# Attention and GLA of a prompt tile emitted in turns, with separate PSUM banks

### What is the reference?

```python
proj = rmsnorm(x) @ w_in                       # q,k,v of A | q,k,v,r of B | decay | ga, gb
# branch A, per 64-frame chunk and head
p = softmax(q @ k_band.T * 64**-0.5 + bias)    # this chunk and the 8 before it
oa = p @ v_band
# branch B, per 64-frame chunk and head
b = cumsum(log_sigmoid(dlr @ w_decay_up + b_decay) / 16)
o = tril(q*exp(b) @ (k*exp(-b)).T) @ v + (q*exp(b)) @ S
S = exp(b_last) * S + (k*exp(b_last - b)).T @ v
ob = rmsnorm(o) * silu(r)
mix = sigmoid(ga) * (oa @ w_proj_a) + sigmoid(gb) * (ob @ w_proj_b)
x = x + rmsnorm(mix @ w_out)
x = x + rmsnorm((silu(h @ w_ffn_gate) * (h @ w_ffn_up)) @ w_ffn_down)   # h = rmsnorm(x)
```

### What does the change do?

Attention and GLA of a tile become generators that stop after each piece; a loop takes one piece of each in turn until both are used up, tile by tile. GLA in the prompt groups gets banks 0, 1, 4 and 6, attention uses 2, 3 and 5 for all heads. The sample group and its banks stay as they were.

```diff
-    def gla_tile(t, c, state_only, sample=False):
+    def gla_tile(t, c, state_only, sample=False, bk=None):
+        bk = bk or {"la": 2, "laT": 3, "c": 4, "at": 5, "st": 6}
+        B_la, B_laT, B_c, B_at, B_st = bk["la"], bk["laT"], bk["c"], bk["at"], bk["st"]
...
         A("act", lambda e: e.activation(out=la_neg[:], in_=la_neg[:], func=AF.Ln, bias=1.0), reads=["la_neg"], writes=["la_neg"])
+        yield
...
               reads=["kbt", "ec", "cm%d" % c], writes=["khat%d" % i])
+        yield
...
         A("act", lambda e: e.activation(out=eb[:], in_=bneg[:], func=AF.Exp, scale=-1.0 / 16), reads=["bneg"], writes=["eb"])
+        yield
...
                   reads=["qtl"], writes=["qz%d" % i])
+            yield
...
+              reads=["ps%d" % B_at, "cm%d" % c], writes=["attn_sb"])
+            yield
...
             state_update(0)
             skeys.append((Sbf[par[0]], "Sbf%d" % par[0]))
+        yield
         for hp in range(2):
...
                   reads=["tmpf", "rbs"], writes=["ob_tok"])
+            yield
         if not sample:
             skeys.pop()
             state_update(1)
             skeys.pop()
+        yield
         transpose_to(ob_tok, "ob_tok", 8, obT, "obT", tok0)

     def attn_prompt_tile(t, a):
...
-            bA, bB = (2, 3) if par == 0 else (0, 1)
+            bA, bB = 2, 3
...
-            pb = 5 if h < 4 else 6
+            pb = 5
...
         for h in range(8):
             scores(h)
+            yield
             pv(h)
+            yield
         transpose_to(oa_tok, "oa_tok", 4, oaT, "oaT", tok0)
...
         if kind == "prompt":
+            ibk = {"la": 0, "laT": 1, "c": 4, "at": 6, "st": 6}
             for t in range(ntiles):
-                attn_prompt_tile(t, a0 + t)
-            for t in range(ntiles):
-                gla_tile(t, 64, False)
+                gens = [attn_prompt_tile(t, a0 + t), gla_tile(t, 64, False, bk=ibk)]
+                while gens:
+                    for g_ in list(gens):
+                        try:
+                            next(g_)
+                        except StopIteration:
+                            gens.remove(g_)
```

More of the change, by code:

```diff
@@ L515, in transpose_to @@
           reads=["pst"], writes=[dstkey])
-    def gla_tile(t, c, state_only, sample=False):
+    def gla_tile(t, c, state_only, sample=False, bk=None):
+        bk = bk or {"la": 2, "laT": 3, "c": 4, "at": 5, "st": 6}
+        B_la, B_laT, B_c, B_at, B_st = bk["la"], bk["laT"], bk["c"], bk["at"], bk["st"]
         nch = 128 // c
         tok0 = t * 128
-        A("pe", lambda e: e.matmul(ps[2][:, :], lhsT=dlrT[0:32, tok0:tok0 + 128], rhs=wup_sb[0:32, :], start=True, stop=True),
-          reads=["dlrT", "wup"], writes=["ps2"])
-        A("act", lambda e: e.activation(out=la_neg[:], in_=ps[2][:, :], func=AF.Exp, scale=-1.0), reads=["ps2"], writes=["la_neg"])
+        A("pe", lambda e: e.matmul(ps[B_la][:, :], lhsT=dlrT[0:32, tok0:tok0 + 128], rhs=wup_sb[0:32, :], start=True, stop=True),
+          reads=["dlrT", "wup"], writes=["ps%d" % B_la])
+        A("act", lambda e: e.activation(out=la_neg[:], in_=ps[B_la][:, :], func=AF.Exp, scale=-1.0), reads=["ps%d" % B_la], writes=["la_neg"])
         A("act", lambda e: e.activation(out=la_neg[:], in_=la_neg[:], func=AF.Ln, bias=1.0), reads=["la_neg"], writes=["la_neg"])
-        A("pe", lambda e: e.matmul(ps[4][:, :], lhsT=mask_UT(c), rhs=la_neg[:], start=True, stop=True),
-          reads=["la_neg", "cm%d" % c], writes=["ps4"])
-        A("act", lambda e: e.activation(out=ec[:], in_=ps[4][:, :], func=AF.Exp, scale=-1.0 / 16), reads=["ps4"], writes=["ec"])
+        yield
+        A("pe", lambda e: e.matmul(ps[B_c][:, :], lhsT=mask_UT(c), rhs=la_neg[:], start=True, stop=True),
+          reads=["la_neg", "cm%d" % c], writes=["ps%d" % B_c])
+        A("act", lambda e: e.activation(out=ec[:], in_=ps[B_c][:, :], func=AF.Exp, scale=-1.0 / 16), reads=["ps%d" % B_c], writes=["ec"])
         for i in range(nch):
@@ L530, in gla_tile @@
               reads=["kbt", "ec", "cm%d" % c], writes=["khat%d" % i])
+        yield
         for h in range(4):
-            A("pe", lambda e, h=h: e.matmul(ps[3][:, h * 128:(h + 1) * 128], lhsT=wup_sb[0:32, h * 128:(h + 1) * 128],
+            A("pe", lambda e, h=h: e.matmul(ps[B_laT][:, h * 128:(h + 1) * 128], lhsT=wup_sb[0:32, h * 128:(h + 1) * 128],
                                             rhs=dlrT[0:32, tok0:tok0 + 128], start=True, stop=True),
-              reads=["dlrT", "wup"], writes=["ps3"])
-        A("act", lambda e: e.activation(out=laT_neg[:], in_=ps[3][:, :], func=AF.Exp, scale=-1.0), reads=["ps3"], writes=["laT_neg"])
+              reads=["dlrT", "wup"], writes=["ps%d" % B_laT])
+        A("act", lambda e: e.activation(out=laT_neg[:], in_=ps[B_laT][:, :], func=AF.Exp, scale=-1.0), reads=["ps%d" % B_laT], writes=["laT_neg"])
         A("act", lambda e: e.activation(out=laT_neg[:], in_=laT_neg[:], func=AF.Ln, bias=1.0), reads=["laT_neg"], writes=["laT_neg"])
@@ L551, in gla_tile @@
                   reads=["qtl"], writes=["qz%d" % i])
+            yield
             for h in range(4):
[L553 to L556, removed]
+                A("pe", lambda e, h=h: e.matmul(ps[B_at][:, h * 128:(h + 1) * 128], lhsT=ktl[:, h, :], rhs=qtl[:, h, :], start=True, stop=True),
+                  reads=["ktl", "qtl"], writes=["ps%d" % B_at])
+            A("dve", lambda e: e.tensor_tensor(out=attn_sb[:].rearrange("p h n -> p (h n)"), in0=ps[B_at][:, :], in1=mask_T4(c), op=ALU.mult),
+              reads=["ps%d" % B_at, "cm%d" % c], writes=["attn_sb"])
+            yield
         skeys = []
@@ L566, in state_update @@
                     h = hp * 2 + hh
-                    A("pe", lambda e, i=i, h=h, hh=hh: e.matmul(ps[6][:, hh * 256:(hh + 1) * 256], lhsT=khat[i][:, h * 128:(h + 1) * 128],
+                    A("pe", lambda e, i=i, h=h, hh=hh: e.matmul(ps[B_st][:, hh * 256:(hh + 1) * 256], lhsT=khat[i][:, h * 128:(h + 1) * 128],
                                                                 rhs=vb[:, t, h * 256:(h + 1) * 256], start=True, stop=True),
-                      reads=["khat%d" % i, "vb"], writes=["ps6"])
+                      reads=["khat%d" % i, "vb"], writes=["ps%d" % B_st])
                 for hh in range(2):
@@ L573, in state_update @@
                     A("dve", lambda e, h=h, hh=hh, col=col: e.scalar_tensor_tensor(out=S[:, h, :], in0=S[:, h, :], scalar=eb[:, col:col + 1],
-                                                                                    in1=ps[6][:, hh * 256:(hh + 1) * 256], op0=ALU.mult, op1=ALU.add),
-                      reads=["S", "eb", "ps6"], writes=["S"])
+                                                                                    in1=ps[B_st][:, hh * 256:(hh + 1) * 256], op0=ALU.mult, op1=ALU.add),
+                      reads=["S", "eb", "ps%d" % B_st], writes=["S"])
             if not state_only:
@@ L588, in sample_states @@
                         h = hp * 2 + hh
-                        A("pe", lambda e, b=b, h=h, hh=hh: e.matmul(ps[6][:, hh * 256:(hh + 1) * 256], lhsT=khat[b][:, h * 128:(h + 1) * 128],
+                        A("pe", lambda e, b=b, h=h, hh=hh: e.matmul(ps[B_st][:, hh * 256:(hh + 1) * 256], lhsT=khat[b][:, h * 128:(h + 1) * 128],
                                                                     rhs=vb[:, t, h * 256:(h + 1) * 256], start=True, stop=True),
-                          reads=["khat%d" % b, "vb"], writes=["ps6"])
+                          reads=["khat%d" % b, "vb"], writes=["ps%d" % B_st])
                     for hh in range(2):
@@ L595, in sample_states @@
                         A("dve", lambda e, h=h, hh=hh, col=col, sl=sl: e.scalar_tensor_tensor(out=sl[:, h, :], in0=sl[:, h, :], scalar=eb[:, col:col + 1],
-                                                                                               in1=ps[6][:, hh * 256:(hh + 1) * 256], op0=ALU.mult, op1=ALU.add),
-                          reads=[slk, "eb", "ps6"], writes=[slk])
+                                                                                               in1=ps[B_st][:, hh * 256:(hh + 1) * 256], op0=ALU.mult, op1=ALU.add),
+                          reads=[slk, "eb", "ps%d" % B_st], writes=[slk])
                 A("act", lambda e, b=b: e.dma_start(out=sso[b], in_=fsb[:, b % 2, :]), reads=[slk], dma=True,
@@ L614, in gla_tile @@
                 h = hp * 2 + hh
-                A("pe", lambda e, h=h, hh=hh: e.matmul(ps[4][:, hh * 256:(hh + 1) * 256], lhsT=attn_sb[:, h, :], rhs=vb[:, t, h * 256:(h + 1) * 256],
+                A("pe", lambda e, h=h, hh=hh: e.matmul(ps[B_c][:, hh * 256:(hh + 1) * 256], lhsT=attn_sb[:, h, :], rhs=vb[:, t, h * 256:(h + 1) * 256],
                                                        start=True, stop=False),
-                  reads=["attn_sb", "vb"], writes=["ps4"])
+                  reads=["attn_sb", "vb"], writes=["ps%d" % B_c])
                 for i in range(nch):
@@ L624, in gla_tile @@
```

(28 more changed lines are left out.)

### What did one profiled run look like?

The page is one execution under the profiler, slowest core; times in us unless marked ns, Lnnn a source line. Parts: engine busy times, 40 slices in busy tenths (PEclk is TensorE's granted clock), DMA queues, the critical chain, the costliest instruction groups (busy, mean ns, idle before and its releaser), DMA issues.

```text
span 4231.4 us, 51539 instructions; the slowest of 8 cores (4184.1 to 4231.4 us)
## 1 busy us (share of the span) xinstructions
PE 2609.2 (62%) x16824; PEld 1563.2 (37%) x16824; DVE 1153.5 (27%) x2289; ACT 1492.3 (35%) x3409; POOL 54.5 (1%) x70
## 2 busy tenths in 40 slices
PE   0599999999552464575466466457457367456546
PEld 0244444444331332343244244244244244234324
DVE  1244455555201212311311311311311321221131
ACT  0355666666432123223323223223223323322331
POOL 0000000000001000000000000000000000000000
PEclk9988999999775676686687678578578578568668
DMA  9999311111342551252153144135035035025214
GB/s 142 151 146 146 88 62 65 66 66 66 90 142 25 175 182 60 87 194 84 60 179 125 60 146 159 53 125 187 19 143 202 1 135 205 35 100 181 93 60 150
DMA packets 165045, 470.91 MB, mean 111 GB/s; under 512 B 37744, under 2 KB 99088, under 8 KB 128560
## 3 DMA queue, kind: packets, MB, share of 16 engines
q1 hardware_dynamic: 101008, 411.07, 28.1%
q0 software_dynamic: 59168, 42.38, 9.5%
q10 hardware_dynamic: 4608, 14.16, 0.8%
HBM read 495.80 MB, written 50.36 MB: 129 GB/s over the span
## 4 chain that ended last, share of the span: by engine, by line
PE 51%; DVE 14%; ACT 13%; DMA 13%; issue 8%; ACTq 1%; DVEq 1%; SPq 0%; POOLq 0%
PE ps L1029 14%; PE ps L487 9%; PE ps L479 7%; DMA wblk<-scr_wu 5%; PE ps L949 4%; PE ps L952 4%; DVE S L1075 3%; DMA xg<-w_in 2%; ACT hT L505 2%; DVE stmp L669 2%; PE ps L666 2%; ACT expT L672 2%; DMA wblk<-scr_w_in 1%; ACT expT L674 1%; PE ps L684 1%
## 5 line engine op out<-in xcount | busy, mean ns | idle before, releaser
L1029 PE MATMUL ps<-wblk,aT 128*128 128x512 bf16 x2688 | 627.4, 392 | 63.4 <-DVE S L1075 63.4
L1029 PEld LDWEIGHTS ps<-wblk,aT 128*128 128x128 bf16 x2688 | 261.6, 100 | 391.0 <-issue 163.5
L479 PE MATMUL ps<-hT,wblk 128*128 128x256 bf16 (+3 forms) x2440 | 290.4, 282 | 108.4 <-ACT qTa L774 56.4
L952 PE MATMUL ps<-hT,wblk 128*128 128x256 bf16 (+1 forms) x1584 | 252.1, 316 | 164.3 <-DMA wblk<-scr_wu 164.2
L479 PEld LDWEIGHTS ps<-hT,wblk 128*128 128x128 bf16 (+1 forms) x2440 | 237.9, 103 | 164.0 <-issue 126.9
L669 DVE SCALAR_TENSOR_TENSOR stmp<-ps,biasP_sb 128x384 f32<-128x384 f32 x128 | 71.2, 557 | 731.9 <-PE ps L666 720.0
L949 PE MATMUL ps<-hT,wblk 128*128 128x256 bf16 (+1 forms) x1584 | 241.8, 307 | 37.4 <-ACT hT L505 34.5
L952 PEld LDWEIGHTS ps<-hT,wblk 128*128 128x128 bf16 x1584 | 170.6, 115 | 216.0 <-issue 175.7
L954 ACT ACTIVATE junk<-ps 128x256 bf16<-128x256 f32 (+1 forms) x198 | 73.5, 371 | 497.0 <-PE ps L949 496.9
L955 DVE TENSOR_TENSOR aT<-junk,ps 128x256 bf16<-128x256 bf16 (+1 forms) x198 | 80.5, 406 | 575.0 <-PE ps L952 495.2
L684 PE MATMUL ps<-vA,expT 128*128 128x65 bf16 x640 | 55.0, 236 | 289.7 <-ACT expT L674 289.7
(11 more groups left out here) (196 smaller groups left out, 3676.4 us busy)
## 6 DMA issues: line engine op xcount, KB each, us to landing
wblk<-scr_w_in SPq DMA_DIRECT2D x121, 1024.0 KB, 5.5
xg<-xpre SPq DMA_DIRECT2D x112, 512.0 KB, 3.5
wblk<-scr_wg SPq DMA_DIRECT2D x45, 1024.0 KB, 6.4
wblk<-scr_wu SPq DMA_DIRECT2D x45, 1024.0 KB, 4.9
wblk<-scr_wd SPq DMA_DIRECT2D x36, 1024.0 KB, 6.3
wblk<-scr_wpb SPq DMA_DIRECT2D x18, 1024.0 KB, 4.8
wblk<-scr_wout SPq DMA_DIRECT2D x18, 1024.0 KB, 5.8
wblk<-scr_wd SPq DMA_DIRECT2D x18, 768.0 KB, 6.1
```

The source lines that it names most:

```text
L479: A("pe", lambda e, kc=kc, ob=ob, b=b: e.matmul(ps[b][0:mrows, 0:Tg], lhsT=wblk[slot][:, kc, ob * 128:ob * 128 + mrows], rhs=src[:, kc, 0: ...
L952: A("pe", lambda e, kc=kc, ob=ob, su_=su_: e.matmul(ps[bu][:, 0:Tg], lhsT=wblk[su_][:, kc, ob * 128:(ob + 1) * 128], rhs=hT[:, kc, 0:Tg], ...
L1029: A("pe", lambda e, kc=kc, slot=slot, bank=bank: e.matmul(ps[bank][:, :], lhsT=pp_hT[p][:, kc, :], rhs=wblk[slot][:, kc, :], start=(kc == ...
```

### How fast was the old version?

| | |
|---|---|
| time, median of 2 runs | 4288.82 us (4210.4 to 4367.23) |
| profiled execution: its time / span of its slowest core | 4232.9 us / 4231.4 us |
| spans of the 8 cores | 4184.1 to 4231.4 us |
| PE / VectorE / ScalarE busy | 2609.2 (62%) / 1153.5 (27%) / 1492.3 (35%) us |
| mean granted TensorE clock, by core | 0.773 to 0.786 |
| chain of waits, by engine | PE 51%, DVE 14%, ACT 13%, DMA 13%, issue 8% |

### Faster or slower?

Run time went down by 3.7%.

The time fell: the ratio of the changed kernel to the kernel before is 0.9625, with a 95% interval of 0.9593 to 0.9657. The median of all runs of the changed kernel is 4081.86 us (11 runs, 4043.89 to 4196.42), of the kernel before 4213.74 us (10 runs, 4207.79 to 4371.79); on this chip the cores of a die sometimes run at a lower TensorE clock for a whole execution, which lengthens some runs of any kernel, so the ratios here, and the times given with the experiments, leave such runs out.

A forecast was written before the change was run, and what follows sets the result against it. The prediction took latency, not an engine, as the bound: 15.7 us a tile at most to hide, less 5 us lost, leaves 11 us; over 16 tiles 176 us, and 4232.9 - 176 gives about 4057, put as 4055 us, range 3970 to 4150.

The forecast's parts named there:

- latency and not an engine: Attention and GLA stages of a prompt group, 119.8 us together: engines mostly wait; PE is busy 18.93 and 23.73 us.
- The size, 11 us a tile and 176 us in all: Attention and GLA emitted side by side: 11 us saved a tile after losses, 176 us over 16 tiles.
- five heads meet GLA: Attention beside GLA's ten pieces: five heads can be hidden, 15.7 us a tile at most; three heads stay alone.
- The 5 us: In-order engine queues: a waiting piece holds the other chain back, a loss put at 5 us a tile.
- the single score banks: Attention's scores: no cost, as the next head's scores stand behind value matmuls that already wait for both bank reads.
- the bank shared by two products of GLA: GLA's scores product and state update now share one bank: a cost under 1 us a tile.
- The rival: In-order queues couple the chains at every piece, rounds cost both halves, time stays at 4230 us; within 2% had chance 0.11.
- the clock stays near 0.54 and 0.50: PE clock in the attention and GLA stages: unchanged near 0.54 and 0.50, as PE remains mostly idle.
- the sum of 4057 us: Whole kernel: 4232.9 us less 176 us is about 4057 us, predicted as 4055 us.

### Why was the prediction right, and where its reasoning was not?

The main cause: before, attention and GLA each ran as one chain of short operations in which every engine waited for another. Their stage in a prompt group of two tiles, from the first scores matmul to the first matmul of the merge, took 120.0 us, with PE busy for only some 43 us of it. Emitting the two in turns lets one chain's operations run in the other's waits, and the stage fell to 98.0 us, in all eight groups alike: 176 us. With the new banks and the new tile order but without the turns, the stage took 122.8 us and the kernel was 0.81% slower than before; so the turns carry all of the gain. The Trainium skill, Perfetto Trace Analysis, section Optimization Strategy, says that where the most-contended engine changes over time, interleaving those regimes may help, besides work within each. The traces show a gain from interleaving, 98.0 us against 120.0, although no engine was contended in either part: the busiest, VectorE in GLA, worked 23.90 of 60.80 us.

Point by point:

- That latency and not an engine bounds the stage was right: each engine did the same work in 98.0 us, and in 83.8 us when GLA was cut into sixteen pieces instead of ten.
- The size, 11 us a tile and 176 us in all, came out for the stage: 11.0 us a tile, 176 us over the eight groups.
- The way to that size was wrong. The prediction let the gain go by heads: five heads meet GLA and can be hidden, 15.7 us a tile at most, less 5 us lost where a waiting piece holds the other chain back. The 5 us was an estimate without a sum behind it, and that the difference came out was luck. With the ten pieces of GLA spread over all eight heads the stage took 97.1 us, where a gain by heads gives 86. What the gain followed more closely is the number of turns in which both chains have a piece: five turns saved 5.7 us a tile, ten saved 11.0 or 11.4, and sixteen, with GLA cut finer, saved 18.1, so 1.10 to 1.14 us a turn against the kernel before, and 1.22 to 1.42 against the one with the new banks and tile order but no turns. The count alone is not the whole rule: nine turns with GLA only between whole heads saved 6.5 us, 0.72 us a turn.
- That the single score banks cost nothing was right: heads that run alone take 3.13 us with one pair of banks as with two. That the bank shared by two products of GLA costs under 1 us a tile was right too: with attention and GLA one after the other, the state update waits 0.95 us a tile for it. The new tile order was given no cost; banks and order together cost 1.4 us a tile (122.8 against 120.0 us a group). Separate banks matter elsewhere: with GLA's decay products put into attention's score banks, the stage rose from 98.0 to 103.6 us.
- The rival, that the in-order queues eat the whole gain, was right in part: the second head of a tile, which meets GLA, took 4.42 us from its scores to its value matmuls, and a head alone 2.76 us. The queues did not take it all, because GLA's work ran within that time, there a product of 2.07 us.
- That the clock stays near 0.54 and 0.50 was right, 0.52 over the stage.
- That the sum of 4057 us, put as 4055, lies so near the some 4050 us of the runs that enter the ratio is luck in part, as two errors cancel. It starts from a profiled run of 4232.9 us; the runs of the kernel before that enter the ratio lie some 20 us lower, near 4210. And the ratio 0.9625 is 158 us of that, 18 us less than the stage gave. In the traces of two cores the stretches between the stages, whose code is unchanged, add up to 11 and 15 us more than before. In the other kernels they vary between 1494.7 and 1522.6 us (before: 1506.7 and 1509.5), so this part may be scatter; no run was made on it, and it stays open.

Whether a piece must stand within a head was also tried: with GLA only between whole heads, 6.5 us a tile were saved, against 11.0. So more than half of the gain does not need GLA inside a head. Why a turn inside a head hides more was not shown apart: it fits that GLA's matmuls then fall into PE's wait for the exponentials, but how much each of the ten pieces hides was not measured one by one, nor whether the number of cuts or their place counts.

### What carries over to other kernels?

When two independent chains wait on other engines, emit them in turns, and count the turns in which both still have a piece: here the gain followed that count (1.1 us each, where about half of the turns stood inside a head; 0.72 us each, where none did), not the length of what could be hidden. Cut the chain with fewer pieces until it lasts as long as the other; the same work with sixteen pieces instead of ten took the ratio from 0.9625 to 0.9332. Give each chain its own PSUM banks where the turns meet, and check which waits are new where two products of one chain are put into one bank.

### What did the runs show of the hardware that was not expected?

At the start of the stage of attention and GLA, PE still has the clock of the dense projections before it: granted 1.00 (2.4 GHz), against 0.50 (1.2 GHz) around the start of the group's second tile, after a tile with PE mostly idle. In the changed kernel, windows of the two places:

```profile
3140.00:3151.00 11.00, 10.93 (x93) 8.61 (x90) 0.56 (x1) 4.93 (x13) 0.00 (x0) 1.00 0.58 192
3185.70:3201.00 15.30, 6.54 (x42) 3.53 (x42) 3.67 (x10) 6.42 (x11) 0.00 (x0) 0.50 0.00 0
```

The two float32 matmuls of GLA's first decay product (L522) took 1.12 us in the first and 2.07 us in the second (timeline):

```profile
3149.84 1.12 PE L522 MATMUL ps<-wup_sb,dlrT 32*128 32x512 f32 x2
...
3153.00 0.59 ACT L524 ACTIVATE la_neg<-ps 128x512 f32<-128x512 f32 x1
...
3198.91 2.07 PE L522 MATMUL ps<-wup_sb,dlrT 32*128 32x512 f32 x2
```

Before, that product came after both tiles of attention and took 2.07 us for each tile:

```profile
2959.53 2.07 PE L520 MATMUL ps<-wup_sb,dlrT 32*128 32x512 f32 x2
...
2990.39 2.07 PE L520 MATMUL ps<-wup_sb,dlrT 32*128 32x512 f32 x2
```

So a float32 product moved up to the end of a dense stretch got its 1 us a group cheaper, with no change to the product itself. It is no visible part of the 176 us: the product was done at 3150.96, and ScalarE, busy with the first head's exponentials, read it only at 3153.00; at 2.07 us it would have been done at 3151.91, still in time.
